# Attention in steps of two head pairs: scores of both, transposes of both, value products of both

### Which function is being tuned?

```python
# latents: 16 query columns x 8 rows at a time, keys of 32 columns (local) and 128 cached context keys
s_loc = einsum('bjqhd,bjlhd->bhjql', qr, kr) * scale + bias
s_ctx = einsum('bjqhd,bnhd->bhjqn', qr, ctx_k) * scale
p = softmax(concatenate([s_loc, s_ctx], -1), -1)
o = einsum('bhjql,bjlhd->bjqhd', p[..., :L], vr) + einsum('bhjqn,bnhd->bjqhd', p[..., L:], ctx_v)
# context tokens: plain softmax attention over 128 keys
```

### What was edited?

TensorE's loop goes over k with two units in a step: S(2k), S(2k + 1), then T(2k - 2), T(2k - 1), then V(2k - 2), V(2k - 1). Mix transposes move beside the unit transposes. DVE's order in a step becomes copy(2k - 2, 1), weigh(2k), copy(2k - 1, 1), weigh(2k + 1), then `mix_low`, `split_lo`, and the group's work, whose reciprocal and `nao` copy come last. ACT's is copy(2k - 2, 0), copy(2k - 1, 0), then all four exponentials of units 2k and 2k + 1, then the rest. The second mix tile goes to bank 6, an output bank, so V(0) waits for `mix_low` of it instead of S(3). The banks of scores, transposes and outputs, and the buffers `sp` and `pt`, stay two deep as they are.

```diff
-        MIX_BANKS = [7, 3, 7, 7, 7]
+        MIX_BANKS = [7, 6, 7, 7, 7]
 # ACT
-                for i in range(NPU + 3):
-                    if i < NPU:
-                        exponentials(i, 0)
-                    if 1 <= i < NPU + 1:
-                        copy_transposed(i - 1, 0)
-                    if i < NPU:
-                        exponentials(i, 1)
...
+                for k in range(NPU // 2 + 2):
+                    if k == 2:
+                        mix_high((3,), layer)
+                    if 1 <= k <= NPU // 2:
+                        copy_transposed(2 * k - 2, 0)
+                        copy_transposed(2 * k - 1, 0)
+                    if k == 1:
+                        mix_high((2,), layer)
+                    if k == 2:
+                        mix_high((4,), layer)
+                    for u in (2 * k, 2 * k + 1):
+                        if u < NPU:
+                            exponentials(u, 0)
+                            exponentials(u, 1)
...
+                    if k == 0:
+                        mix_high((0, 1), layer)
+                    if k == 2:
                         split_hi(31, layer)
 # DVE
+                for k in range(NPU // 2 + 3):
+                    if 1 <= k <= NPU // 2:
+                        copy_transposed(2 * k - 2, layer)
+                    if k == 2:
+                        mix_low((3,), layer)
+                    if 1 <= k < NPU // 2:
+                        na_weigh(2 * k, layer)
+                    if 1 <= k <= NPU // 2:
+                        copy_transposed(2 * k - 1, layer)
+                    if k < NPU // 2:
+                        na_weigh(2 * k + 1, layer)
+                    if k < 3:
+                        mix_low(((0, 1), (2,), (4,))[k], layer)
+                    if k == 2:
                         split_lo(31, layer)
...
+                    if 2 <= k <= NPU // 2 and k % 2 == 0:
+                        g = (k - 2) // 2
+                        dve.wait_ge(na_e, at(na_e, layer, 2 * NQB * (g + 1)))
+                        dve.reciprocal(rec[:, g % 2, :], esum[:, g % 2, :]).then_inc(na_r, 1)
+                        dve.wait_ge(na_av, at(na_av, layer, NQB * (g + 1)))
+                        dve.tensor_copy(nao[:, g % 2, :], bank[NA_O[g % 2]][:]).then_inc(na_c, 1)
 # PE
-                    elif n == 1:
-                        pe.wait_ge(na_m, at(na_m, layer, 4))
-                if u == 3:
-                    pe.wait_ge(mix_lo, at(mix_lo, layer, 2))
+                for k in range(NPU // 2 + 1):
+                    two = (2 * k - 2, 2 * k - 1)
+                    if 2 * k < NPU:
+                        if k:
+                            na_scores(2 * k, layer)
+                        na_scores(2 * k + 1, layer)
+                    if k == 0:
+                        mix_transposes((0, 1), layer)
+                        continue
+                    if k == 2:
+                        mix_transposes((3,), layer)
+                    na_transposes(two[0], layer)
+                    if 2 * k == NPU:
                         out_products(0, (0, 1), layer)
+                    na_transposes(two[1], layer)
+                    if k == 1:
+                        mix_transposes((2,), layer)
+                        pe.wait_ge(v_moved, at(v_moved, layer, PER[v_moved]))
+                        pe.wait_ge(mix_lo, at(mix_lo, layer, 2))
+                    if k == 2:
+                        mix_transposes((4,), layer)
+                    if k == 3:
+                        pe.wait_ge(mix_lo, at(mix_lo, layer, NT))
+                    na_values(two[0], layer)
+                    na_values(two[1], layer)
+                    if 2 * k == NPU:
                         out_products(0, (2, 3, 4), layer)
+                        na_outputs(GROUPS - 1, layer)
+                    elif k >= 3 and k % 2:
+                        na_outputs((k - 3) // 2, layer)
```

More of the change, by code:

```diff
@@ L1187, in copy_transposed @@
                     act.activation(pt[:, u % 2, e, 0:n], bank[NA_T[e]][:, 0:n], ACT.Copy).then_inc(na_p, 1)
-                for i in range(NPU + 3):
-                    if i < NPU:
-                        exponentials(i, 0)
-                    if 1 <= i < NPU + 1:
-                        copy_transposed(i - 1, 0)
-                    if i < NPU:
-                        exponentials(i, 1)
[L1196 to L1201, removed]
+                for k in range(NPU // 2 + 2):
[12 more added lines that the diff above has]
+                            exponentials(u, 1)
+                        if u == 0:
+                            split_hi(30, layer)
+                            kq_evac(NB_IN - 1, 3, layer)
+                    if k == 0:
+                        mix_high((0, 1), layer)
+                    if k == 2:
                         split_hi(31, layer)
-                    if i == 18:
+                    if k == 9:
                         act.wait_ge(mod_done, at(mod_done, layer, MOD_ALL - 1))
                         store_gates(0, layer)
-                    if i >= 6 and i % 4 == 2:
-                        g = (i - 6) // 4
+                    if k >= 3 and k % 2:
+                        g = (k - 3) // 2
                         act.wait_ge(na_n, at(na_n, layer, g + 1))
@@ L1924, in _ @@
                         na_weigh(0, layer)
[L1926 to L1931, removed]
+                for k in range(NPU // 2 + 3):
[12 more added lines that the diff above has]
+                    if k == 2:
                         split_lo(31, layer)
-                    if 1 <= i < NPU + 1:
-                        copy_transposed(i - 1, layer)
-                    if i == 14:
+                    if k == 7:
                         dve.wait_ge(*freed(stream_ada(ADA_MIX - 1), layer))
@@ L1938, in _ @@
                         times_gain(2 * KD, C_PM, 0.0, layer).then_inc(mod_done, 1)
[L1939 to L1946, removed]
+                    if k >= 3 and k % 2:
+                        g = (k - 3) // 2
                         dve.wait_ge(mix_tp, at(mix_tp, layer, NT + g + 1))
                         dve.tensor_tensor(nao[:, g % 2, :], nao[:, g % 2, :], bank[NA_O[g % 2]][:], ALU.mult).then_inc(na_n, 1)
-                    if i >= 7 and i % 4 == 3 or i == NPU + 2:
-                        g = HP if i == NPU + 2 else (i - 7) // 4
+                    if k >= 4 and k % 2 == 0:
+                        g = (k - 4) // 2
                         dve.wait_ge(mix_hi, at(mix_hi, layer, NT + g + 1))
@@ L2410, in mix_transposes @@
                         pe.wait_ge(kq_T, at(kq_T, layer, 8))
-                    elif n == 1:
-                        pe.wait_ge(na_m, at(na_m, layer, 4))
-                    else:
+                    elif n >= 2:
                         pe.wait_ge(mix_lo, at(mix_lo, layer, 1 if n == 2 else n))
@@ L2620, in _ @@
                             na_scores(0, layer)
[L2622 to L2625, removed]
-                        out_products(0, (0, 1), layer)
-                    if i == NPU + 2:
-                        out_products(0, (2, 3, 4), layer)
[L2629 to L2640, removed]
+                for k in range(NPU // 2 + 1):
[11 more added lines that the diff above has]
+                    if 2 * k == NPU:
+                        out_products(0, (0, 1), layer)
+                    na_transposes(two[1], layer)
[10 more added lines that the diff above has]
+                    if 2 * k == NPU:
+                        out_products(0, (2, 3, 4), layer)
+                        na_outputs(GROUPS - 1, layer)
+                    elif k >= 3 and k % 2:
+                        na_outputs((k - 3) // 2, layer)
```

### Where does the old version spend its time?

One profiled execution on the slowest core, in us unless ns is written; L12 is line 12 of the kernel. 1 busy time (PEld: TensorE's weight loads), 2 busy tenths in 40 slices (PEclk: granted clock), 3 DMA queues, 4 the chain that ended last, 5 costly groups with the idle time before them and its releaser, 6 DMA issues.

```text
span 1588.0 us, 28228 instructions
## 1 busy us (share of the span) xinstructions
PE 1567.4 (99%) x9688; PEld 1387.7 (87%) x9688; DVE 1313.5 (83%) x2295; ACT 772.5 (49%) x1443; POOL 389.5 (25%) x302
## 2 busy tenths in 40 slices
PE   7999999999999999999999999999999999999998
PEld 6788898789999999888878879977899999998886
DVE  7899787668999999966669987876699999998575
ACT  6433235538655555524383323363775555563333
POOL 0042012001555555300000600120035555541000
PEclk9999999999999999999999999999999999999999
DMA  9444375051222222454414444812412223235451
GB/s 363 140 131 158 99 270 164 14 146 54 79 81 79 85 88 85 152 161 163 149 40 146 142 131 155 276 61 87 76 66 80 83 89 92 80 93 180 126 186 66
DMA packets 66221, 195.05 MB, mean 123 GB/s; under 512 B 15444, under 2 KB 16852, under 8 KB 65880
## 3 DMA queue, kind: packets, MB, share of 16 engines
q1 hardware_dynamic: 50840, 175.54, 34.9%
q10 hardware_dynamic: 15296, 18.39, 3.6%
HBM read 187.05 MB, written 6.85 MB: 122 GB/s over the span
## 4 chain that ended last, share of the span: by engine, by line
PE 86%; DVE 7%; issue 3%; ACT 1%; DVEq 0%; ACTq 0%
PE bank L2155 12%; PE bank L2156 12%; PE bank L2157 12%; PE bank L2673 10%; PE bank L2674 10%; PE bank L2672 10%; PE bank L2311 2%; PE bank L2313 2%; PE bank L2315 2%; DVE ada_sq L1387 2%; PE bank L2467 2%; PE bank L2453 2%; DVE w_lo L1376 1%; PE bank L2177 1%; PE bank L2441 1%
## 5 line engine op out<-in xcount | busy, mean ns | idle before, releaser
L788 ACT ACTIVATE w_hi<-raw 128x1024 fp32r<-128x1024 f32 (+1 forms) x120 | 123.1, 1029 | 379.2 <-PE bank L2157 297.4
L1376 DVE TENSOR_TENSOR w_lo<-raw,w_hi 128x1024 fp32r<-128x1024 f32 (+1 forms) x128 | 154.3, 1213 | 113.6 <-ACT w_hi L788 113.2
L2155 PE MATMUL bank<-w_hi,aT_lo 128*128 128x512 f32 x520 | 210.3, 404 | 2.7 <-DVE aT_lo L1840 2.5
L2156 PE MATMUL bank<-w_lo,aT_hi 128*128 128x512 f32 x520 | 205.7, 396 | 0.0
L2157 PE MATMUL bank<-w_hi,aT_hi 128*128 128x512 f32 x520 | 205.2, 395 | 0.0
L2672 PE MATMUL bank<-aT_hi,w_lo 128*128 128x322 f32 x640 | 198.9, 311 | 0.7 <-DVE u L2020 0.7
L2673 PE MATMUL bank<-aT_lo,w_hi 128*128 128x322 f32 x640 | 199.4, 312 | 0.0
L2674 PE MATMUL bank<-aT_hi,w_hi 128*128 128x322 f32 x640 | 198.7, 310 | 0.0
L1268 ACT ACTIVATE w_hi<-raw 128x512 fp32r<-128x512 f32 x200 | 118.0, 628 | 147.4 <-POOL raw L668 139.4
L2155 PE MATMUL bank<-w_hi,m_lo 128*128 128x512 f32 x400 | 158.5, 396 | 0.0
L2156 PE MATMUL bank<-w_lo,m_hi 128*128 128x512 f32 x400 | 157.3, 393 | 0.0
(11 more groups left out here) (292 smaller groups left out, 3866.0 us busy)
## 6 DMA issues: line engine op xcount, KB each, us to landing
raw<-in_stream SPq DMA_DIRECT2D x304, 512.0 KB, 3.7
lead<-in_lead SPq DMA_DIRECT2D x16, 512.0 KB, 12.0
bias<-in_bias ACTq DMA_DIRECT2D x8, 896.0 KB, 10.4
na_v<-vn ACTq DMA_DIRECT2D x2, 1280.0 KB, 8.5
x<-in_xs SPq DMA_DIRECT2D x4, 512.0 KB, 13.7
vt<-na_v ACTq DMA_DIRECT2D x16, 128.0 KB
gb_mix<-gates ACTq DMA_DIRECT2D x2, 1024.0 KB, 4.5
gb_ffn<-gates ACTq DMA_DIRECT2D x8, 256.0 KB, 4.5
```

Of the source, the lines that this page charges most:

```text
L788: act.activation(w_hi[:, g % 4, 0:n], raw[:, s % 4, 0:n], ACT.Copy).then_inc(hi_done, 1)
L1376: dve.tensor_tensor(w_lo[:, g % 4, 0:n], raw[:, s % 4, 0:n], w_hi[:, g % 4, 0:n].bitcast(F32), ALU.subtract).then_inc(raw_free[s % 4], 1)
L2155: pe.matmul(out, ll, rh, start=start, stop=False)
L2156: pe.matmul(out, lh, rl, start=False, stop=False)
```

### How long did it take before?

| | us |
|---|---|
| median of 3 runs | 1589.21 (1588.29 to 1589.90) |
| the profiled execution, its own time | 1589.82 |
| its span in the trace | 1588.0 |
| PE busy | 1567.4 |
| DVE busy | 1313.5 |
| ACT busy | 772.5 |

### What was predicted before the run?

TensorE was taken to bound the kernel; -0.1 + 1.5 + 1.0 + 0.4 = 2.8 us per layer, 5.6 in all, on a median of 1589.2 gave 1594.8 us. Range 1588 to 1600, with 0.52 on 1592.4 to 1598.

### What happened to the run time?

New time over old: 1.0048, so close to no change.

The changed kernel takes 1596.63 us (median of 6, 1595.72 to 1597.95) against 1588.99 of the kernel before in the same comparison (1588.29 to 1589.90): 7.6 us more, a ratio of 1.0048 with a 95% interval of 1.0035 to 1.0061. The forecast was 1594.8 and 5.6 us more. The profiled execution took 1596.20, with a span of 1594.3.

A forecast was written before the change was run, and what follows sets the result against it.

The forecast's parts named there:

- What bounds the kernel: TensorE, busy 99% of the span, sets the attention stage's pace; a microsecond in its stream is one in the result.
- The gain of the pairing: Attention stage: two units pay the array's shape changes once, saving 0.53 us per double step (low end 0.43).
- The transposes' bank: T(2k - 1) waits for copies from banks 4 and 5, starting at 1.19 us, not 0.64; 0.63 lost per double step.
- V(2k - 1) behind DVE: V(2k - 1) waits for DVE's weigh(2k) and copy(2k - 1, 1), 0.15 us late in the mean per double step.
- the jam: Opening: T(5) stands still some 2.4 us in two pieces, behind `split_hi(31)` and `split_lo`; 1.5 us in the layer sum.
- The opening: Walk from S(1) to S(8): 0.1 us ahead of before at S(6), 1.4 us behind at S(8).
- The end: From S(16) to the first output product: 0.45 us more than before, through stalls for T(14), T(15) and whole copies.
- The sum: Attention stage: -0.1 + 1.5 + 1.0 + 0.4 = 2.8 us more in a layer, 5.6 us in both.
- the ring: Rival, much slower: T, weigh and copy wait in DVE's fixed order, 0.55 us per double step; 1604 us; chance 0.14.
- Longer by less than can be told: Rival: the opening's delay behind `split_hi(31)` is smaller; without it 1.3 us longer per layer, 1591.8 us; chance 0.24.
- Faster: Rival: shape changes decide and copies are short enough; 1579.6 us with both costs zero, otherwise 1586; chance 0.10.

The follow-up runs named there:

- the last experiment: Step order S(2k), S(2k+1), T(2k-1), V(2k-3), V(2k-2), T(2k), with last weight tile's split and T(0) moved; against the kernel before: 1584.98 us, ratio 0.9975.
- The two kernels with a second copy: ACT copies each unit's transposes twice: changed kernel with split ahead of the exponentials, 1600.44 us; kernel before, 1591.51 us.
- the first experiment: Changed kernel with ACT doing the last weight tile's high half ahead of the four exponentials in step k = 2: 1591.51 us, ratio 1.0010 to the kernel before.
- the bank alone: Kernel before with only the second retention (mix) tile moved to bank 6, order untouched: 1594.22 us, ratio 1.0029.
- the jam in the old order: Kernel before with ACT's high half of the last weight tile one step later (step 5 instead of 4): 1594.95 us, ratio 1.0037.

### Why was the prediction right, and what it missed?

*What bounds the kernel.* Right: all between the stages kept its length to 0.05 us, and each microsecond of the stages came out in the result.

*The gain of the pairing.* Right, and 0.53 is the size, not 0.43. The changes at S and V are worth 0.36 in a double step, as the last experiment shows; S(8) and S(9) together take 1.40 us here (282.79 to 284.19) and 1.61 before, so the whole 0.21 of one change goes. For T the trace gives it only as a remainder. T(6) to V(6) lost 0.61 us (2.06 against 0.64 + 0.64 + 0.17), V(7) is 0.20 late (2.90 against 2.06 + 0.64), and the double step is 0.27 longer than before, which leaves 0.54 for all three changes. A double step takes 5.26 us, forecast 4.97 + 0.25 = 5.22. By the latency that the Trainium skill gives for a lone warm bf16 matmul ("TensorE: Matmul & The Clock Gate", section "Single matmul latency") each of the three changes saved would be worth an estimated 0.05 us more, which makes 5.22 - 0.15 = 5.07; the trace does not bear it out.

*The transposes' bank.* Right: 1.22 us between the two T (forecast 1.19), and 2.06 from T to V (2.08). The two kernels with a second copy show it as a cause. The rule of the Trainium skill ("Perfetto Trace Analysis", section "Identifying Performance Opportunities") that a repeated gap on the engine that should be full can mean too little SBUF or PSUM for the next tile fits: the trace has eighteen such waits, and the last experiment's kernel, in which the order no longer needs a second bank, has none in its middle.

*V(2k - 1) behind DVE.* Right: 2.90 us after T(2k - 2), forecast 2.89, at the end of DVE's copy plus 0.15. The forecast had said that the waits of TensorE would name V on DVE's copy, and T on it by 0.1 us in each step. They name neither, outside the jam. V(7) stands in the two times alone, and no experiment took this cost away by itself.

*The opening.* S(6) comes 14.12 us after S(1), forecast 14.17; T(5)'s second half 18.91 after, forecast 18.96. The jam, its order of events and its length are as walked through: T(5)'s second half starts 3.38 us after T(4) where 0.96 would do, so 2.4 us are lost, as forecast.

*The end.* From S(16) to the first output product 8.30 us (305.55 to 313.85), forecast 8.25.

*The sum.* 2.8 us in a layer was forecast; layer 1 has 3.03, layer 0 has 4.48. The term that is missing is the clock. The step "the jam" ended with the wait itself. In layer 0 the granted clock also fell to half behind the wait, and V and `na_outputs` ran at half speed, 1.5 us. With it the sum is 2 x 2.8 + 1.5 = 7.1 of 7.6. In the six runs it seems to happen once or more often: the three with a mean clock of 0.999 took 1595.72 to 1596.20, the three with 0.998 took 1597.07 to 1597.95. That the latter had it in both layers is a reading of these means, not shown by a trace.

The forecast of 5.6 us stands 2.0 below the measured 7.6, three quarters of it the clock. The two slips of addition in the prediction are small and leave the forecast as it is: the ring's 9.9 us would make 1604.7 and not 1604, and the gain at 0.43 with half the ring 1601.6 and not 1600.

*The rivals.* "Longer by less than can be told" named the right switch: without the jam I gave 2.6 us above the kernel before (1591.8), and the first experiment measured 1.9 above (1591.5). "Faster" failed where it was said to fail, at the two T into one bank; the last experiment shows that the pauses at S and V were really to be had, once the order keeps the T apart. The ring of DVE did not form: in the double step shown DVE is busy for 3.63 of 5.26 us (282.79 to 288.05).

### What carries over to other kernels?

Putting like work together saves the changes of the array's shape, but it also takes away what covered the copy between two users of one bank: count the cover before the change, and pair only those pieces that need no buffer of each other (here S with S and V with V, with the T apart, 3.8 us faster). When an order is rewritten, follow each one-off piece of work that stands in it, and what is queued behind it: here one weight split behind four exponentials, with the clock that fell after it, was three quarters of the loss. Where TensorE seems busy through a change, look at its weight loads too: the wait that ate half of a gain stood only there. A single long wait of TensorE (1.5 us here) should be priced with the clock that may fall behind it, not by its length alone.

### What did the runs show of the hardware that was not expected?

Behind a single idle stretch of TensorE, in a stage in which it is otherwise full, the granted clock can fall to 1.2 GHz, and mostly it fell late. The traces have six such stretches:

| kernel, layer | idle, us | work resumed | half clock |
|---|---|---|---|
| changed, 0 | 1.50 | 278.19 | about 279.2 to 282.6 |
| changed, 1 | 1.50 | 1058.67 | none |
| the bank alone, 0 | 1.57 | 265.32 | about 266.0 to 269.4 |
| the bank alone, 1 | 1.57 | 1043.96 | none |
| the jam in the old order, 0 | 2.08 | 279.66 | about 279.3 to 286.1 |
| the jam in the old order, 1 | 2.08 | 1060.32 | about 1061.0 to 1064.4 |

The price was 1.5 and 1.35 us where the other layer has no fall, and 3.0 and 1.6 us in the last two rows. The length of the idle stretch alone does not decide: in the changed kernel TensorE also stood idle for 2.81 us before 21.30, waiting for ACT, and the granted clock stayed at 1.00 behind it. What decides between two equal waits no run here shows.

The changes of shape between 64\*128, 128\*128 and 128\*64 cost 0.16 to 0.21 us each, and a part of 64 keys in the shape 64\*64 adds one inside a V: V(7) takes 0.95 us where V(6) takes 0.80. Following pieces of one shape do not pay it: S(8) takes 0.65 us in front of S(9) and 0.75 in front of a T, and S(9) behind S(8) 0.75 instead of 0.86. So for this pair about half of the change lay in the piece before it and half in the piece behind.
